# A block's router and the first step of its expert stage: one more copy on ScalarE, logits in halves, and half of the first tokens turned inside the expert product

**Profile.** The page is one execution under the profiler, slowest core; times in us unless marked ns, Lnnn a source line. Parts: engine busy times, 40 slices in busy tenths (PEclk is TensorE's granted clock), DMA queues, the critical chain, the costliest instruction groups (busy, mean ns, idle before and its releaser), DMA issues.

```text
span 1985.1 us, 26865 instructions
## 1 busy us (share of the span) xinstructions
PE 1837.4 (93%) x11184; PEld 1092.4 (55%) x11184; DVE 814.7 (41%) x1253; ACT 442.9 (22%) x775; POOL 117.6 (6%) x136
## 2 busy tenths in 40 slices
PE   7999999999999999899889899999999988878786
PEld 5888766677888433333323488877897322222222
DVE  2666655665854322222211468567656010101001
ACT  3312244443222200000000342344443000000000
POOL 1080000000000000000000043000000000000000
PEclk8999999999999999999999999999999989999999
DMA  9625421123747999999999666643588999999997
GB/s 338 223 98 176 133 67 51 54 64 108 253 154 284 349 412 425 429 429 428 428 428 427 272 202 234 201 149 107 176 277 340 384 428 428 428 428 428 428 428 304
DMA packets 88848, 565.56 MB, mean 285 GB/s; under 512 B 9689, under 2 KB 9841, under 8 KB 66225
## 3 DMA queue, kind: packets, MB, share of 16 engines
q1 hardware_dynamic: 87696, 557.73, 71.8%
q0 software_dynamic: 512, 4.40, 0.6%
q10 hardware_dynamic: 544, 2.10, 0.3%
HBM read 563.11 MB, written 1.07 MB: 284 GB/s over the span
## 4 chain that ended last, share of the span: by engine, by line
PE 69%; DMA 23%; DVE 4%; issue 2%; ACT 1%; SPq 1%; POOL 0%; DVEq 0%; ACTq 0%
PE PS L1006 44%; PE PS L1550 19%; DMA e_h<-in_moe_w 15%; DMA arena<-in_moe_w 5%; DMA e_wr<-in_moe_w 2%; PE PS L1492 1%; PE PS L1286 1%; PE PS L1308 1%; DMA ring_par<-in_w_mod 1%; DMA ring_par<-in_w_in 0%; PE PS L1519 0%; SPq L908 0%; DVE small L2387 0%; PE PS L1059 0%; DVE wr L2079 0%
## 5 line engine op out<-in xcount | busy, mean ns | idle before, releaser
L1006 PE MATMUL PS<-hTr,wr 128*128 128x512 f32 (+1 forms) x2688 | 518.4, 348 | 4.6 <-DVE hTr L2169 3.4
L1006 PEld LDWEIGHTS PS<-hTr,wr 128*128 128x128 f32 x2688 | 427.4, 190 | 72.2 <-issue 10.9
L1550 PE MATMUL PS<-arena 128*32 128x512 f32 x1264 | 258.3, 605 | 32.2 <-DMA e_wr<-in_moe_w 15.6
L1550 PE MATMUL PS<-e_h,arena 128*32 128x512 f32 x1088 | 244.0, 616 | 27.8 <-DMA e_h<-in_moe_w 15.9
L2079 DVE TENSOR_TENSOR wr<-ring_par,wr 128x1024 fp32r<-128x1024 f32 x148 | 186.0, 1257 | 144.1 <-ACT wr L1642 143.6
L1642 ACT ACTIVATE wr<-ring_par 128x1024 fp32r<-128x1024 f32 x148 | 156.4, 1057 | 273.1 <-PE PS L1006 268.8
L1550 PE MATMUL PS<-e_wr,arena 128*32 128x512 f32 x656 | 188.3, 604 | 13.4 <-DMA e_h<-in_moe_w 11.7
L1550 PE MATMUL PS<-arena,nab 128*32 128x512 f32 x1024 | 187.1, 596 | 7.6 <-DMA arena<-in_moe_w 5.7
L1006 PE MATMUL PS<-wr,hTr 128*128 128x512 f32 x816 | 188.6, 391 | 0.0
L2602 DVE TENSOR_TENSOR x_work<-x_work,PS 128x512 f32<-128x512 f32 x72 | 45.7, 684 | 336.7 <-PE PS L1006 336.7
L1006 PEld LDWEIGHTS PS<-wr,hTr 128*128 128x128 f32 x816 | 151.9, 188 | 33.2 <-DVE wr L2079 1.0
(11 more groups left out here) (229 smaller groups left out, 1786.8 us busy)
## 6 DMA issues: line engine op xcount, KB each, us to landing
arena<-in_moe_w SPq DMA_DIRECT2D x83, 2048.0 KB, 17.3
e_h<-in_moe_w SPq DMA_DIRECT2D x52, 2048.0 KB, 17.4
ring_par<-in_w_in SPq DMA_DIRECT2D x136, 512.0 KB, 3.7
e_wr<-in_moe_w SPq DMA_DIRECT2D x27, 2048.0 KB, 17.3
ring_par<-in_w_mod SPq DMA_DIRECT2D x92, 512.0 KB, 4.4
arena<-in_moe_w SPq DMA_DIRECT2D x48, 512.0 KB, 10.7
ring_par<-in_w_br SPq DMA_DIRECT2D x64, 256.0 KB, 3.4
e_h<-in_moe_w SPq DMA_DIRECT2D x20, 512.0 KB, 15.7
```

The lines of the kernel that those rows point to most:

```text
L1006: return nc.tensor.matmul(o, a, b, start=first, stop=last)
L1550: ins = nc.tensor.matmul(PS[r:r + CAP, bank + h, :], src[:, k, r:r + CAP], space[:, kk * D + h * 512:kk * D + (h + 1) * 512], start=(k == ...
```

**Starting point.**

- median of 3 runs: 1986.56 us (1986.43 to 1986.79)
- the profiled execution: 1986.88 us
- its span: 1985.1 us
- TensorE matmul busy: 1837.4 us (93%)
- VectorE busy: 814.7 us (41%)
- ScalarE busy: 442.9 us (22%)
- GpSimd busy: 117.6 us (6%)
- HBM read: 563.11 MB, 284 GB/s over the span
- mean granted TensorE clock: 0.981

**Reference program.**

```python
def ec_moe(h, router_w, w1, w3, w2):
    aff = softmax(h @ router_w)                  # 16 experts
    gate, idx = top_k(swapaxes(aff, 1, 2), cap)  # each expert picks cap = 32 tokens
    xs = h[idx]
    hid = silu(xs @ w1) * (xs @ w3)
    y = (hid @ w2) * gate
    return zeros.at[idx].add(y)

hx2 = rmsnorm(x_lat, norm2_g) * (1 + sc2) + sh2
x_lat = x_lat + g2 * ec_moe(hx2, ...)
# layer 0 only: the same for x_ctx, with its own modulation
```

**Patch.** Router. ScalarE copies half 0 of every tile, so that VectorE has only the halves 1. The row logits are computed in two parts, k = 0 to 3 after ScalarE's copies and k = 4 to 7 after VectorE's. In layer 0 the shifts stand ahead of the fourth tile's transposes, and the fourth tile's square stands behind all four copies. In layer 1 the shifts stand ahead of all transposes, write to bank 7, and take the place of two of three fillers; ScalarE's second copy stands ahead of the second square.

First pack. The transposes of half 0 stand inside the gather, ahead of its last step; VectorE modulates half 0 before it copies half 1; the transposes of half 1 stand inside the first product, between its halves j, and the product waits for their modulation there.

All packs. One multiplication and one addition over both streams take the place of one for each stream (this touches layer 0 alone; layer 1 has one stream).

```diff
-        ACT_COPIES = [[m for m in range(n) if n == 2 or m != n - 2] for n in NT]
+        ACT_COPIES = [list(range(n)) for n in NT]
...
-        xs_mul = packs("xs_mul", 4, 2)
-        xs_ready = packs("xs_ready", 4, 2)
+        xs_mul = packs("xs_mul", 2, 2)
+        xs_ready = packs("xs_ready", 2, 2)
...
+        def shift_bank(l):
+            return 0 if NT[l] == 4 else 7
...
+                def shifts():
+
+                    quarters(shift_bank(l), 1, range(NT[l]), lambda m, k: par[:, P_RW + k * E:P_RW + (k + 2) * E],
+                             lambda m, k: modB[:, 1, m // 2, k:k + 1]).then_inc(shift_logits.sem, 1)
 
                 pe.wait_ge(par_loaded[l], 16)
                 pe.wait_ge(*rw_scaled.at(l, 1))
                 if NT[l] == 2:
-                    keep_busy(3)
+                    shifts()
+                    keep_busy(1)
                 for m in range(NT[l]):
+                    if NT[l] == 4 and m == 3:
+                        pe.wait_ge(*turned_act.at(l, 1))
+                        shifts()
                     turn_rows(m)
                     if NT[l] == 2 and m == 0:
                         keep_busy(1)
-                pe.wait_ge(*turned_act.at(l, 1))
-                quarters(0, 1, range(NT[l]), lambda m, k: par[:, P_RW + k * E:P_RW + (k + 2) * E],
-                         lambda m, k: modB[:, 1, m // 2, k:k + 1]).then_inc(shift_logits.sem, 1)
-                pe.wait_ge(*turned_act.at(l, len(ACT_COPIES[l])))
-                pe.wait_ge(*turned_dve.at(l, 2 * NT[l] - len(ACT_COPIES[l])))
-                row_logits(range(NT[l])).then_inc(logitsT.sem, 1)
+                pe.wait_ge(*turned_act.at(l, NT[l]))
+                row_logits(range(NT[l]), range(KD // 2))
+                pe.wait_ge(*turned_dve.at(l, NT[l]))
+                row_logits(range(NT[l]), range(KD // 2, KD)).then_inc(logitsT.sem, 1)
...
-                def gather(i):
+                def gather(i, between=None):
 
                     when(sel_ready, NS, NS, i)
                     for h in range(2):
                         for j in range(2):
+                            if between is not None and (h, j) == (1, 1):
+                                between()
...
+                def turn_half(i, bk):
+
+                    when((tok_act, tok_dve)[bk], 1, 1, i)
+                    for k4 in range(4):
+                        ins = nc.tensor.transpose(PS[:, 2 + bk, k4 * 128:(k4 + 1) * 128],
+                                                  paired(toks, 4 * bk + k4), ident)
+                    ins.then_inc(xs_made.sem, 1)
...
+                def second_half(i, first):
+                    if first:
+                        turn_half(i, 1)
+                    when(xs_ready, 2, 2, i)
+
                 def pack(i, first, last):
-                    when(xs_ready, 2 * NS, NS, i)
-                    expert(i, first, last, 0, lambda: when(xs_ready, 2 * NS, 2 * NS, i))
+                    when(xs_ready, 2, 1, i)
+                    expert(i, first, last, 0, lambda: second_half(i, first))
...
-                gather(0)
-                turn_tokens(0)
+                gather(0, lambda: turn_half(0, 0))
                 pack(0, True, False)
...
                     added_square(2)
-                    turned_copy(0)
-                    turned_copy(1)
+                    for m in range(4):
+                        turned_copy(m)
                     added_square(3)
-                    turned_copy(3)
                 else:
                     added_square(0)
                     turned_copy(0)
+                    turned_copy(1)
                     added_square(1)
-                    turned_copy(1)
...
-                def token_modulate(i):
...
+                def token_modulate(i, bk):
+                    when(xs_made, 2, bk + 1, i)
+                    n_ = G * CAP
+                    o = xsT[:, 4 * bk:4 * bk + 4, :].rearrange("p k (s n) -> p k s n", s=NS)
+                    src = PS[:, 2 + bk, :].rearrange("p (k s n) -> p k s n", k=4, s=NS)
+                    ga, sh = (mod[:, 1, 0:NS, 4 * bk:4 * bk + 4].rearrange("p s k -> p k s").unsqueeze(3)
+                              .broadcast_to([128, 4, NS, n_]) for mod in (modA, modB))
+                    nc.vector.tensor_tensor(o, src, ga, ALU.mult).then_inc(xs_mul.sem, 1)
+                    when(xs_mul, 2, bk + 1, i)
+                    nc.vector.tensor_tensor(o, o, sh, ALU.add).then_inc(xs_ready.sem, 1)
...
+                token_modulate(0, 0)
                 token_copy(0)
-                token_modulate(0)
+                token_modulate(0, 1)
```

More of the change, by code:

```diff
@@ L1413, in _, with quarters @@
                 LB = logits_bank(l)
-                def quarters(bank, n, ms, weights, moving):
-                    for k in range(KD):
+                def quarters(bank, n, ms, weights, moving, ks=range(KD)):
+                    for k in ks:
                         for m in ms:
@@ L1426, in keep_busy, with row_logits @@
                         mm(PS[:, 6, 0:256], ident, cst[:, C_COS:C_COS + 256], True, True)
-                def row_logits(ms):
+                def row_logits(ms, ks):
                     return quarters(LB, 128, ms, lambda m, k: rwm[:, m // 2, k * E:(k + 2) * E],
-                                    lambda m, k: xT[:, at_tile(m), k * 128:(k + 1) * 128])
+                                    lambda m, k: xT[:, at_tile(m), k * 128:(k + 1) * 128], ks)
+                def shifts():
+                    quarters(shift_bank(l), 1, range(NT[l]), lambda m, k: par[:, P_RW + k * E:P_RW + (k + 2) * E],
+                             lambda m, k: modB[:, 1, m // 2, k:k + 1]).then_inc(shift_logits.sem, 1)
                 pe.wait_ge(par_loaded[l], 16)
@@ L1495, in gather @@
                         ins.then_inc(gathered.sem, 1)
-                def turn_tokens(i):
[L1499 to L1504, removed]
+                def turn_half(i, bk):
[4 more added lines that the diff above has]
+                    ins.then_inc(xs_made.sem, 1)
+                def turn_tokens(i):
+                    turn_half(i, 0)
+                    turn_half(i, 1)
                 def turn_weights(i):
@@ L1896, in _ @@
                     turned_copy(0)
+                    turned_copy(1)
                     added_square(1)
-                    turned_copy(1)
                 act.wait_ge(*shift_logits.at(l, 1))
                 rows = 32 * NT[l]
-                nc.scalar.activation(shT[0:rows, :], PS[0:rows, 0, 0:1].broadcast_to([rows, 128]), ACT.Copy)\
+                nc.scalar.activation(shT[0:rows, :], PS[0:rows, shift_bank(l), 0:1].broadcast_to([rows, 128]), ACT.Copy)\
                     .then_inc(shift_spread.sem, 1)
@@ L2625, in pack @@
                     if not last:
-                        token_modulate(i + 1)
+                        token_modulate(i + 1, 0)
+                        token_modulate(i + 1, 1)
                     when(y_sum, 1, 1, i)
```

**Predicted.** TensorE was taken to pace the kernel until the load issues at 727.75 and 1572.99, DMA engines afterwards. Layer 0's +1.01 and layer 1's +2.53 made +3.5 us, giving 1990.1 us, range 1986.0 to 1992.6.

**Effect.** About level: a run takes 0.14% more time than it did.

The changed kernel took 1990.68 us (median of 17 runs, 1988.42 to 1993.0), the kernel before 1987.38 us in the same comparison (17 runs, 1985.68 to 1990.2). The ratio is 1.0014, 95% interval 1.0008 to 1.0021: 1.6 to 4.2 us slower, where 3.5 was forecast. The runs of either kernel spread over some 4.5 us, more than the difference, so no single pair of runs shows it, only the medians of 17; the traces show it row by row.

A forecast was written before the change was run, and what follows sets the result against it.

The forecast's parts named there:

- router, layer 0: Layer 0's row logits start at 653.20 instead of 653.43, as ScalarE takes one of VectorE's five copies: gain 0.23 us.
- router, layer 1: Layer 1's logits start earlier because ScalarE's copy goes ahead of the square: gain 0.66 us.
- start of product, layer 0: Layer 0's first expert product starts at 670.58 instead of 671.70: gain 1.12 us.
- start of product, layer 1: Layer 1's first expert product starts at 1536.88 instead of 1537.76: gain 0.88 us.
- stall, layer 0: Inside layer 0's first product, TensorE turns the second half and waits for both VectorE steps: 2.36 us lost.
- stall and lost side-by-side run, layer 1: Inside layer 1's first product: 2.36 us stall plus 1.71 us because full-width transposes can't run beside the first half's matmuls.
- What bounds the kernel: Expert stage: TensorE's time counts in full until the load issues at 727.75 and 1572.99; from then loads end the waits.
- a cover: Router: VectorE's second-half copy, late square and shifts hide under other work; taken as zero, up to 0.3 us if not.
- Rival C: TensorE's clock falls in the first product's stall, adding 3.0 us: 1993.1, or 1996 for two falls; chance 0.12.
- A: Stall is hidden: DMA engines pace everything and only the earlier first freed buffer counts, 1983.7 us; chance 0.08.
- B: Stall is shorter, without the 1.71 or with 1.6 instead of 2.36 in each layer: about 1988.4 us; chance 0.18.
- the whole 1.71: Layer 1's first product: full-width transposes start 1.71 us past where the second half's matmuls start now.

The follow-up runs named there:

- e1: Kernel before with the router's edits alone, gather, turning and modulations as before; 1987.21 us against 1987.88, ratio 0.9995.
- e2: Kernel before with one edit: in each layer's first pack the second half is turned between the first product's halves; 1994.37 us, ratio 1.0036.
- e4: Kernel before with 14 filler steps between the halves of the first product in each layer's first pack; 2001.91 us, ratio 1.007.
- e5: Kernel before with the same 14 filler steps in each layer's last pack, behind a wait for ScalarE's copy; 1989.74 us against 1987.99, ratio 1.0007.
- e3: Changed kernel with the second half's transposes behind the first quarter of the first product's first buffer pair; 1986.89 us against 1987.88 for the kernel before.
- e6: The program of e3 timed once more; 1985.97 us against 1987.99 for the kernel before, ratio 0.999.

**Why the prediction was right, step by step.**

| step | forecast | measured |
|---|---|---|
| router, layer 0 | -0.23 | -0.33 (e1) |
| router, layer 1 | -0.66 | -0.66 (e1) |
| start of product, layer 0 | -1.12 | -1.12 (changed, less e1) |
| start of product, layer 1 | -0.88 | -0.88 (changed, less e1) |
| stall, layer 0 | +2.36 | +2.40 |
| stall and lost side-by-side run, layer 1 | +4.07 | +4.07 |
| sum | +3.54 | +3.48 by the ways, +3.3 by the medians |

**What bounds the kernel** was the step on which all the others hung, that TensorE paces the end up to the issues that the kernel before made at 727.75 and 1572.99. e2 and e4 put 6.7 and 14.4 us of delay ahead of these issues and got 7.2 and 13.9 in the total; e5 put the same fillers behind them and got at most 3.2. The prediction has loads end every wait from there on; for the last pack of layer 0 that holds only with little to spare, as e5's trace shows.

**The router** was mis-sized by 0.1 in layer 0: I had charged 0.1 for going back to transposes behind the shifts, and the rows show none (650.59 to 650.60). What I called a cover held, the late square among them.

**The start of the product** in layer 0 took the merged modulation at layer 1's price. It measures so: the multiplication starts at 667.69, the addition at 668.42 and takes 0.69.

**The stall** has its four parts in the rows: from the last row of matmuls (its start about 675.6, with room 0.43 later) to the transposes at 676.17 it is 0.14; to VectorE's start at 676.95 it is 0.78 (forecast 0.80); both steps and the way to the product 1.47 (forecast 1.46). The 0.14 stands at a turn of form. The Trainium skill's page TensorEngine Tiling (Array Packing), Key Properties, says that a change of tiling mode drains TensorE. The trace agrees going in (0.14); at the router's shifts nothing shows coming back (650.59 to 650.60), so a turn has no fixed price here.

**Rival C** didn't come about in the stalls: PEclk is 1.00 in both windows of the changed kernel. **A** is ruled out by e2 and e4. **B** is ruled out by the ways, which show the whole 1.71 as well (1.28 of lost overlap and one row of 0.43).

The median came out 0.6 us above the forecast 1990.1 because the kernel before, too, took 0.8 us more in this comparison than in the three runs that the forecast started from; the difference is what was forecast.

The spans of the two profiles differ by 6.1 us, 2.6 more than the sum of the ways. Little of that is the change's. The changed kernel's profile reached the router 1.09 us earlier (649.63 and 648.54) and layer 1's router 4.03 later (1516.87 and 1520.90). Of its own, layer 0's way to the late issue explains +0.95 of it; the other 4.17 arose between layer 0's late issue and layer 1's router. Of these, 0.57 lie ahead of layer 0's last product, within the spread of the other traces, and 3.60 behind its start (416.23 against 412.63 us), where the program is the same; the two falls of the clock in the last section make up 3.0 of them.

**What to carry to other kernels.**

Ask of a stage that the DMA engines fill which issue of a load waits on an engine, and whether the engines are dry when it comes: up to that issue the engine's time counts in full (14.4 us put in, 13.9 out), behind it only where its waits for loads don't cover it (12.6 in, at most 3.2 out by the total; nothing in layer 1, some in layer 0, whose last pack had less waiting to give). Work that feeds the second half of a product belongs behind the first steps of the product and not between its halves: there it costs its own time and the turns of form (0.8 us here), between the halves also the wait for the steps behind it and any overlap across the boundary (2.4 and 4.1 us). When totals spread over several microseconds, compare ways between two events in one trace.

**What the hardware showed that I had not expected.**

TensorE's clock can fall in one execution and not in another, at the same instructions. In the stretch of layer 1 around 1335 both programs are alike. Timeline of TensorE, kernel before:

```profile
1332.24 1.16 PE L1006 MATMUL PS<-arena,x_work 128*128 128x128 f32 x8 [1.21 <-DVE x_work L2349]
1333.82 0.66 PE L1286 MATMUL PS<-cst,x_work 128*128 128x128 f32 x4 [0.41 <-DVE x_work L2364]
1334.23 1.68 PE L1006 MATMUL PS<-hTr,wr 128*128 128x256 f32 x12
```

and the changed kernel:

```profile
1334.13 1.16 PE L1009 MATMUL PS<-arena,x_work 128*128 128x128 f32 x8 [1.21 <-DVE x_work L2368]
1335.71 0.66 PE L1289 MATMUL PS<-cst,x_work 128*128 128x128 f32 x4 [0.41 <-DVE x_work L2383]
1336.12 2.81 PE L1009 MATMUL PS<-hTr,wr 128*128 128x256 f32 x12
```

The waits in front are the same to 0.01 us (1.21, 0.41), yet the twelve matmuls take 1.68 us in one and 2.81 in the other, and the eight behind them 1.89 and 2.35. The windows of the changed kernel:

```profile
1332.00:1342.00 10.00, 8.38 (x44) 6.55 (x42) 5.73 (x12) 3.94 (x9) 1.35 (x1) 0.83 0.35 131
1104.00:1112.00 8.00, 7.33 (x56) 2.25 (x60) 0.00 (x0) 0.00 (x0) 0.00 (x0) 0.79 1.03 410
```

against the kernel before:

```profile
1332.00:1342.00 10.00, 9.34 (x65) 7.97 (x66) 7.12 (x14) 5.40 (x13) 0.00 (x0) 1.00 0.33 123
1104.00:1112.00 8.00, 7.76 (x74) 2.90 (x78) 0.00 (x0) 0.00 (x0) 0.00 (x0) 1.00 1.02 408
```

At 1104 to 1112 the clock also fell in the profiles of e1 and e2 (0.79 in each) and in e3's (0.88), and not in e6's (1.00), which is the program of e3. Layer 0's last product, which these windows hold, lasts 14.00 us in the kernel before and in e6 and 15.41 in the changed kernel. So one program, e3's and e6's, can go either way here. In the changed kernel's profile the two falls cost 1.41 and 1.59 us; how much of the spread of the totals such falls make up isn't shown. Why these executions and not the others is left open. My prediction took a fall to need a longer idle time than 1.96 us; here one came behind waits of 1.21 and 0.41, so rival C had been nearer than I made it. PEclk stayed 1.00 through the stalls in both profiles that have them, the changed kernel's and e2's; that it did so in every execution is not shown.
